# The order in which an attention stage issues its jobs, changed

**Profiler page.** One profiled execution on the slowest core, in us unless ns is written; L12 is line 12 of the kernel. 1 busy time (PEld: TensorE's weight loads), 2 busy tenths in 40 slices (PEclk: granted clock), 3 DMA queues, 4 the chain that ended last, 5 costly groups with the idle time before them and its releaser, 6 DMA issues. The chain is left out here.

```text
span 4311.2 us, 38119 instructions
## 1 busy us (share of the span) xinstructions
PE 3914.0 (91%) x12454; PEld 2008.9 (47%) x12455; DVE 1654.9 (38%) x4251; ACT 942.9 (22%) x1824; POOL 441.5 (10%) x596
## 2 busy tenths in 40 slices
PE   6999977999999998489999999949999999999899
PEld 3555565555555554134444444434444444444344
DVE  1111103454555554676777677640000000000344
ACT  1211102444444444000111111101111111111232
POOL 1111143111112211000000000000000000000221
PEclk9999966999899998699999999969999999999899
DMA  3111125000000000401011111137746457556332
GB/s 134 52 49 44 42 53 201 10 6 8 8 6 11 11 11 8 164 31 50 32 42 50 42 38 45 39 137 282 277 161 224 161 219 282 215 196 236 124 124 92
DMA packets 178890, 421.90 MB, mean 98 GB/s; under 512 B 11733, under 2 KB 40409, under 8 KB 178808
## 3 DMA queue, kind: packets, MB, share of 16 engines
q1 hardware_dynamic: 145808, 311.96, 20.6%
q10 hardware_dynamic: 20200, 62.61, 3.8%
q0 software_dynamic: 12800, 46.27, 3.0%
HBM read 332.81 MB, written 88.01 MB: 98 GB/s over the span
## 5 line engine op out<-in xcount | busy, mean ns | idle before, releaser
L1432 DVE SCALAR_TENSOR_TENSOR d_conv_acc<-d_conv_in,d_conv_tapsT,d_conv_acc 128x128 f32<-128x128 f32 x2040 | 540.9, 344 | 0.0
L465 PE MATMUL a_Z<-w_proj,a_hT 128*128 128x512 f32 (+1 forms) x1280 | 506.9, 557 | 0.7 <-ACT a_hT L342 0.7
L1335 PE MATMUL d_G<-w_merge,d_hT 128*128 128x512 f32 x1024 | 449.9, 598 | 3.5 <-DMA d_hT<-hT_d 3.5
L1778 PE MATMUL e_Y<-w_down,e_hT 128*128 128x512 f32 x752 | 333.9, 597 | 33.9 <-issue 33.9
L465 PEld LDWEIGHTS a_Z<-w_proj,a_hT 128*128 128x128 f32 x1280 | 242.9, 191 | 254.0 <-issue 239.0
L1760 PE MATMUL e_G<-w_gate,e_xT 128*128 128x512 f32 x752 | 333.5, 597 | 0.9 <-DVE e_xT L1809 0.9
L1764 PE MATMUL e_U<-w_up,e_xT 128*128 128x512 f32 x752 | 330.4, 592 | 0.0
L1041 ACT ACTIVATE b_pT_ring<-b_X 128x512 f32<-128x512 f32 x412 | 244.5, 598 | 319.9 <-PE b_X L963 237.4
L1335 PEld LDWEIGHTS d_G<-w_merge,d_hT 128*128 128x128 f32 x1024 | 194.1, 192 | 236.8 <-issue 236.8
L978 PE MATMUL b_O<-b_pT_ring,vsel 128*65 128x512 f32 x544 | 276.8, 603 | 1.4 <-ACT b_pT_ring L1041 1.4
L1813 DVE TENSOR_TENSOR e_h_rows<-e_U,e_silu 128x512 f32<-128x512 f32 x47 | 32.5, 692 | 620.4 <-PE e_U L1764 620.4
(11 more groups left out here) (352 smaller groups left out, 4631.2 us busy)
## 6 DMA issues: line engine op xcount, KB each, us to landing
w_gate<-in_w_exp_gate SPq DMA_DIRECT2D x32, 2048.0 KB, 11.5
w_up<-in_w_exp_up SPq DMA_DIRECT2D x32, 2048.0 KB, 16.4
w_down<-in_w_exp_down SPq DMA_DIRECT2D x32, 2048.0 KB, 22.1
y_d<-e_y_rows ACTq DMA_DIRECT2D x47, 512.0 KB, 9.1
y_d<-zero_row SPq DMA_DIRECT2D x1, 16384.0 KB, 53.6
w_proj<-in_w_in SPq DMA_DIRECT2D x4, 2048.0 KB, 15.0
a_x_rows<-in_x SPq DMA_DIRECT2D x16, 512.0 KB
hT_d<-a_hT SPq DMA_DIRECT2D x16, 512.0 KB, 2.6
```

The source lines that it names most:

```text
L465: last = nc.tensor.matmul(Z[n][:, 0:m], hT[:, k, :], w[:, k, o:o + m], start=(k == 0), stop=(k == KD - 1))
L1335: last = nc.tensor.matmul(G[b][:, :], hT[:, k, :], K.wm[half][:, k, ts(b, HALF)], start=(k == 0), stop=(k == KD - 1))
L1432: ins = nc.vector.scalar_tensor_tensor(acc[:, k, :], src, cwT[:, k, t:t + 1], acc[:, k, :], ALU.mult, ALU.add)
L1778: last = nc.tensor.matmul(Y[b][:, :], hT[:, k, :], wd[par][:, k, ts(b, 512)], start=(k == 0), stop=(k == KF - 1))
```

**Starting point.**

| what | us |
|---|---|
| time before, median of 3 runs | 4312.65 |
| lowest and highest of these | 4311.38, 4314.0 |
| the profiled execution's own time | 4312.85 |
| its span | 4311.2 |
| TensorE matmuls busy in the span | 3914.0 (91%) |
| VectorE busy in the span | 1654.9 (38%) |
| ScalarE busy in the span | 942.9 (22%) |

**Task.**

```python
pc = masked_softmax(q @ kc.T * scale - slope * dist, c_end <= t)   # compressed branch
oc = pc @ vc
imp = sum_over_heads(pc) @ overlap                 # importance of each block of 64 keys
idx = top_k(where(valid, imp + forced, -BIG), 8)   # the blocks of the selected branch
ps = masked_softmax(q @ k_sel[idx].T * scale - slope * dist, mask); os = ps @ v_sel[idx]
pw = masked_softmax(q @ k_win.T * scale - slope * dist, 0 <= d < 512); ow = pw @ v_win
o = gates[0] * oc + gates[1] * os + gates[2] * ow
```

**Change tried.** The job `norm` is taken out of the group that also holds Xc and cv, and stands some M jobs ahead of them in the filler. C of group 1 stands behind the first M and the Xm of group 0. In the window's part, Xm of group 0 stands one M job behind its fin. `spread` no longer only pulls Xm in front of a group's first S: it pulls Xm in front of the S one before that, and fin in front of the S two before. The instructions of each job stay as they were.

```diff
--- before.py
+++ after.py
@@ -663,8 +663,11 @@
     whole = sum(map(share, filler))
     out, n, done = [], 0, 0
     for k, x in enumerate(body):
-        if x[0] == "S" and x == score_jobs(*x[1:4])[0]:
-            need = ("Xm",) + x[1:4]
+        for ahead, kind in ((1, "Xm"), (2, "fin")):
+            soon = [y for y in body[k:] if y[0] == "S"][ahead:ahead + 1]
+            if x[0] != "S" or not soon or soon[0] != score_jobs(*soon[0][1:4])[0]:
+                continue
+            need = (kind,) + soon[0][1:4]
             while need in filler[n:]:
                 out.append(filler[n])
                 done += share(filler[n])
@@ -683,32 +686,32 @@
         return [("Q", t, 0), ("low", t, 0), ("Q", t, 1), ("low", t, 1), ("C", t, 0), ("C", t, 1)]
 
     def probs(t):
-        return [("norm", t, 0), ("norm", t, 1), ("Xc", t, 0), ("Xc", t, 1), ("cv", t)]
+        return [("Xc", t, 0), ("Xc", t, 1), ("cv", t)]
+
+    def norms(t):
+        return [("norm", t, 0), ("norm", t, 1)]
 
     def largest(t, br, g):
         return max_jobs(t, br, g) + [("fin", t, br, g)]
 
     def window(t):
-        return ([("Xb", t)] + largest(t, 0, 0) + largest(t, 0, 1) + [("Xm", t, 0, 0), ("Xm", t, 0, 1)])
-    seq = first(0) + probs(0) + [("blocks", 0)] + window(0)
+        a, b = largest(t, 0, 0), largest(t, 0, 1)
+        return [("Xb", t)] + a + b[:1] + [("Xm", t, 0, 0)] + b[1:] + [("Xm", t, 0, 1)]
+    seq = first(0) + norms(0) + probs(0) + [("blocks", 0)] + window(0)
     for t in range(NT):
         more = t + 1 < NT
         body = []
         for br in range(2):
             for g in range(NKV):
                 body += score_jobs(t, br, g) + [("last", t, br, g)]
-        filler = []
-        rows = largest(t, 1, 0)
+        a, b = largest(t, 1, 0), max_jobs(t, 1, 1)
         if more:
-            filler += rows[:2] + first(t + 1) + rows[2:] + probs(t + 1)
+            q, c = first(t + 1)[:4], first(t + 1)[4:]
+            filler = a[:2] + q[:2] + a[2:4] + q[2:] + a[4:] + c[:1] + b[:1] + [("Xm", t, 1, 0)] + c[1:]
+            filler += b[1:4] + norms(t + 1) + b[4:] + probs(t + 1) + [("fin", t, 1, 1), ("blocks", t + 1)]
+            filler += [("Xm", t, 1, 1)] + window(t + 1)
         else:
-            filler += rows
-        filler += [("Xm", t, 1, 0)] + largest(t, 1, 1)
-        if more:
-            filler += [("blocks", t + 1)]
-        filler += [("Xm", t, 1, 1)]
-        if more:
-            filler += window(t + 1)
+            filler = a + b[:2] + [("Xm", t, 1, 0)] + b[2:] + [("fin", t, 1, 1), ("Xm", t, 1, 1)]
         seq += spread(body, filler)
 
     out, pend, later = [], [], []
```

**Outcome.** Run time went down by 0.62%.

The changed kernel takes 4285.28 us (median of 4, 4282.8 to 4288.91), against 4312.07 us for the kernel before (median of 4, 4311.38 to 4314.0). The ratio is 0.9938, 95% interval 0.9921 to 0.9955: the change gains 27 us, 0.6%. The forecast was 4284.

What follows compares the result with a forecast made beforehand. TensorE was taken to bound the attention stage; its three targeted waits would give 34 us, new waits cost 5 us, net 29 us: 4312.65 - 29 = 4284 us, with a range of 4264 to 4304.

Steps and rivals of the forecast that it cites:

- TensorE sets the pace: Attention stage: TensorE is busy 87.77 to 92.42 us of every 100, so only its idle time can be won.
- The three waits of TensorE that the change aims at: Attention stage: TensorE's waits for normalization, extra rows' copy and maximum, 48.0 us together, would fall by 34 us.
- The wait for the normalization: Before TensorE transposes the probabilities: of 28.2 us about 21 go; 7.0 lie in the last four tiles.
- that for the copy: Before a group's first scores, TensorE waits for ScalarE's copy of the extra rows: of 12.4 us, 10 go.
- The wait before Xm: Before the transpose of the extra rows, TensorE waits for VectorE's maximum: of 7.4 us about 3 go.
- New waits would cost 5 us: Attention stage: maxima pulled forward come in denser runs, each needing a PSUM bank that VectorE frees; 5 us lost.
- The clock: Attention stage: granted clock anywhere from 0.91 to 1.00, cause not seen; widens the range by some 10 us either way.

Runs made afterwards that it cites:

- the run with the pull: Kernel before with norm moved, Xm and fin pulled earlier by the changed spread, window's order changed, old filler order otherwise: 4295.84 us, ratio 0.9953.

**Why the prediction was right in its sum and wrong in its terms.**

The time, 4285.3 us, is 1 us from the forecast of 4284. That is luck: two terms of the sum missed by nearly the same amount, in opposite directions.

Main cause. In tiles 1 to 6 TensorE paused 2.5 to 3.3 us before it transposed the probabilities, because VectorE still had maxima to reduce and then the normalization, one instruction of which took 2.65 and 2.87 us instead of 0.23 in two of these tiles. Five of these six pauses came with 10.2 or 13.7 us at 1.2 GHz. The change puts other work between normalization and transpose; the pauses go, and the time at the low clock between 750 and 1190 us falls from 58.0 us to 0. With the normalization moved alone the kernel took 4272.5 us, 40 us less than before, so this part is enough for the whole gain and more. With it put back directly in front of the transpose, and the rest of the change kept, the kernel took 4292.6 us, 20 us less than before, with pauses of at most 1.95 us and 3.4 us at the low clock in the same stretch: the rest of the new order shortens the same pauses, so the two gains do not add up. With the order left as before and 15 matmuls of no use put into each pause, it took 4290.0 us, 25 us less than the 4315.3 beside it: the clock, in these tiles alone, is worth about that much. In tiles 0 to 5 the filled pauses brought 22.6 of the 38.3 us that the change brought there (531.3 us before, 508.7 with them, 493.0 changed); the other 15.7 us are left for the shorter waits.

Point by point:

- That TensorE sets the pace: right. In the stretches of 100 us that reach from 780 to 1180 us it is now busy 95.8 to 98.5 us.
- The three waits of TensorE that the change aims at (for VectorE's normalization, for ScalarE's copy of the extra rows, for VectorE's maximum before their transpose) would fall by 34 of 48.0 us: nearly right in amount. They fell by 37.5, to 10.5. The wait for the normalization went wholly (28.2 to 0, where I kept 7), that for the copy too (12.4 to 0, where I kept 2). The wait before Xm did not fall by 3 but rose from 7.4 to 10.5 us.
- New waits would cost 5 us: this step failed. The other waits of the stage rose from 27.9 (75.9 in all, less the 48.0) to 61.9 us (72.4 less 10.5), by 34.0: mostly, M and S wait for banks that VectorE or ScalarE still has to read. All waits together fell by only 3.5 us. I had expected new waits from denser runs of maxima, but the waits for banks with maxima rose by only 5.3 us. The largest part, 17.1 us, is for ScalarE's exponentials of the compressed scores (job C, which the change also moved). This part is just as large with the normalization put back, and absent in every kernel with the old order of the filler. The kernels with the old order took 491.2 to 494.0 us for tiles 6 to 15, the two with the new order 502.4 and 505.8. Denser maxima did cost time elsewhere: with the earlier Xm and fin and the window's order added to the moved normalization, but the old filler, TensorE waited 9.7 us for VectorE before maxima, and the kernel went from 4272.5 to 4295.8 us.
- The clock was left out of the sum and put into the range as something without a cause: the second step that failed, by about as much. The time at 1.2 GHz in the stage fell from 123.4 to 58.1 us. The stage became 29.9 us shorter and its waits fell by 3.5 us, which leaves about 26 us for the clock, an estimate, where my sum had nothing. The trace had it: the low stretches lay at the longest waits for the normalization, and "28.2 us, 18 times, longest 3.3" says that a few of them are long. I priced the sum of these waits and not the longest.

The two misses, 29 us too little for new waits and about 26 us too little for the clock, have opposite signs and nearly cancel. Tiles 0 to 5 gained 38.3 us, more than the whole forecast, and tiles 6 to 15 lost 8.4 us where I expected a gain.

The Trainium skill, on its page TensorE: Matmul & The Clock Gate, section What's actually happening, describes half rate as the default that activity releases. The trace agrees in this, that only 1.2 and 2.4 GHz occur and that the low one came with the pauses (58.0 us of it with them, none in the same stretch without).

**What to carry to other kernels.**

In a stage bound by TensorE, read the longest of a wait beside its sum, and look at the granted clock right behind it: here 3 us of pause cost another 4.3 us at the low clock. A job moved forward to hide one wait needs a bank and a VectorE slot earlier; try each part of a reordering alone, since here one part gained 40 us, the rest without it 20 us, and both together 27 us (4272.5, 4292.6 and 4285.3 us). To learn what the clock is worth, fill the pause with useless matmuls in front of the wait.

**What the runs showed of the hardware.**

VectorE's TENSOR_SCALAR on 128x4 fp32 in SBUF took 0.23 us, but up to 2.88 us (in the run with ten matmuls in each pause) when it met a copy or subtraction of GpSimd in SBUF, and it then ended within 0.04 us of GpSimd's instruction. This happened six times behind tile 0 in the kernel before, with 0.41 to 2.87 us, and not once there with the normalization moved alone. In the changed kernel the collision is back in tiles 7, 9 and 10, longest in tile 9:

```profile
1342.05 3.44 POOL L856 TENSOR_TENSOR b_keyA_win<-kwinT,b_keyB_win 64x1280 fp32r<-64x1280 f32 x1
1342.63 0.17 DVE L1128 RECIPROCAL b_rcp_c<-b_sum_c 128x4 f32<-128x4 f32 x1
1342.84 2.67 DVE L1129 TENSOR_SCALAR b_rcp_c<-b_rcp_c,has_cmp 128x4 f32<-128x4 f32 x1
...
1346.89 0.49 PE L965 MATMUL b_X<-b_q_high_twice,keyA 128*128 128x512 f32 x1 [2.80 <-DVE b_max_sel L1139]
```

VectorE is held for 2.67 us, the maximum behind it is taken late, TensorE waits 2.80 us for that bank, and 3.4 us at the low clock follow. The RECIPROCAL of the same size, during the same GpSimd instruction, was not slowed. The Trainium skill, on its page SBUF — State Buffer, section SBUF: two separate sides, says that VectorE and GpSimd share one port pair as an exclusive lock, taken by some VectorE instructions only and held for a whole one. The trace agrees, with 2.87 us on both engines at 1092.6 us. GpSimd's subtraction of 1280 columns took 2.87 to 2.93 us elsewhere behind the first tile of the kernel before, and 3.41 us there and 3.43 and 3.44 us in the changed kernel where a VectorE TENSOR_TENSOR of 0.69 us had started right before it.

The low clock did not need a long pause. It came with one of 1.07 us, and a second of 0.51 us, behind ten bf16 matmuls of 512 columns, and in the run with the pull it came six times, each time behind a pause of only 1.23 to 1.84 us before a maximum. A pause of 2.52 us at 844 us in the kernel before, on the other hand, and one of 1.67 us at 1161 us in the run with ten matmuls in each pause had no low stretch behind them. Which pauses cost the clock is therefore not told by their length alone.
